# Loading the down weights of the experts from ScalarE's DMA queue instead of SyncE's in a 64-expert mixture layer

### Which function is being tuned?

```python
def expert_block(out, blk):
    tok, wr, e = blk
    rows = xpad[tok]                                              # tokens routed to expert e
    y = (jax.nn.silu(rows @ w_gate[e]) * (rows @ w_up[e])) @ w_down[e]
    return out.at[tok].add((y * wr[:, None]).astype(out.dtype)), None
# w_gate, w_up: (64, 1024, 256) f32; w_down: (64, 256, 1024) f32: 1 MB for each expert and matrix
```

### What was edited?

The down loads from the seventh on (load 6 to load 63) leave SyncE's program, with the waits that stood ahead of them. ScalarE's program gets them: in each block i, after the copy of the next block's rows and ahead of the sigmoid, it reads the expert's number from SBUF and issues the load of every j whose buffer was last used by the down multiplication of block i-2. SyncE keeps the gate and up loads and down loads 0 to 5.

```diff
@@ -470,11 +470,6 @@
             for j in range(NGU, E):
                 sp.wait_ge(gu_mm, LAST_USE[j - NGU] + 1)
                 load_gu(j)
-                if j > NDN:
-                    sp.wait_ge(dn_mm, LAST_USE[j - 1 - NDN] + 1)
-                    load_dn(j - 1)
-            sp.wait_ge(dn_mm, LAST_USE[E - 1 - NDN] + 1)
-            load_dn(E - 1)
             sp.wait_ge(gu_mm, LAST_USE[E - NGU] + 1)
             sp.dma_start(ln2[:, 0:D], row_bcast("ln2_g", 0, D)).then_inc(ld_ln2, 16)
             sp.dma_start(ln2[:, D:2 * D], row_bcast("ln2_b", 0, D)).then_inc(ld_ln2, 16)
@@ -818,8 +813,17 @@
                     nc.scalar.activation(xT[i % 2][:, 512 * g:512 * g + 512], PS[2 + g], ACT.Copy).then_inc(xT_a, 1)
 
             xT_copy(0)
+            def load_dn(j):
+                ex = act.value_load(perm_i[0:1, LOADS[j]:LOADS[j] + 1], min_val=0, max_val=E - 1)
+                act.dma_start(dn_flat[j % NDN].rearrange("p (o n) -> p o n", o=1), down_v[bass.ds(ex, 1)].rearrange("o p n -> p o n")).then_inc(ld_dn[j % NDN], 16)
+
+            act.wait_ge(perm_done, 1)
             for i in range(NB):
                 xT_copy(i + 1)
+                for j in range(NDN, E):
+                    if LAST_USE[j - NDN] == i - 2:
+                        act.wait_ge(dn_mm, i - 1)
+                        load_dn(j)
                 act.wait_ge(gu_mm, i + 1)
                 if i:
                     act.wait_ge(h_done, i)
```

### Where does the old version spend its time?

How to read it: one execution, slowest core, us unless ns; L and a number is a source line. 1 busy time by engine, 2 the same in 40 slices (tenths; PEclk the granted TensorE clock), 3 DMA queues, 4 the chain that set the end, 5 groups by cost and what they waited for, 6 DMA issues and landing times.

```text
span 1133.3 us, 12611 instructions
## 1 busy us (share of the span) xinstructions
PE 1002.0 (88%) x4354; PEld 503.9 (44%) x4355; DVE 472.6 (42%) x1137; ACT 228.1 (20%) x416; POOL 244.0 (22%) x138
## 2 busy tenths in 40 slices
PE   5798877999899897999999999989989899989930
PEld 3344535777544543444444444434434334434410
DVE  0347857777355753332323323213222233223116
ACT  2124435555400211111111111101111111111001
POOL 1036667000000010221222212112111122112113
PEclk9899989999999998999999999989999999999975
DMA  9914434500300477699999999999999769999524
GB/s 363 392 74 157 168 120 189 230 2 1 119 19 38 167 274 292 204 351 379 386 392 374 358 349 395 378 354 363 350 351 363 271 218 390 397 398 383 211 52 191
DMA packets 55910, 296.37 MB, mean 262 GB/s; under 512 B 12066, under 2 KB 12322, under 8 KB 28834
## 3 DMA queue, kind: packets, MB, share of 16 engines
q1 hardware_dynamic: 40292, 259.84, 57.2%
q0 software_dynamic: 14976, 33.59, 11.9%
q10 hardware_dynamic: 576, 2.10, 0.5%
HBM read 280.79 MB, written 35.65 MB: 279 GB/s over the span
## 4 chain that ended last, share of the span: by engine, by line
PE 49%; SPq 18%; DMA 17%; DVE 9%; issue 4%; ACT 2%; POOL 0%; POOLq 0%; DVEq 0%; ACTq 0%
DMA ring<-in_w_up_dram 12%; PE psum L1071 10%; PE psum L1212 7%; SPq L448 6%; SPq L452 6%; PE psum L1077 5%; PE psum L1047 5%; SPq L447 4%; DVE stat L1350 4%; PE psum L937 3%; PE psum L976 3%; PE psum L988 3%; PE psum L1000 3%; PE psum L1230 3%; PE psum L1188 2%
## 5 line engine op out<-in xcount | busy, mean ns | idle before, releaser
L1661 DVE SCALAR_TENSOR_TENSOR pmix<-psum,iw,pmix 128x256 f32<-128x256 f32 x52 | 25.1, 484 | 349.6 <-ACT pmix L826 349.6
L1071 PE MATMUL psum<-ring,lnr 128*128 128x512 f32 x384 | 170.3, 597 | 0.0
L1212 PE MATMUL psum<-ring,lnr 128*64 128x512 f32 x384 | 115.6, 643 | 21.3 <-DMA ring<-in_w_up_dram 18.5
L592 POOL DMA_INDIRECT acc_rows<-xm,sidx x52 | 83.7, 1609 | 141.7 <-DVE xm L1680 74.8
L1071 PEld LDWEIGHTS psum<-ring,lnr 128*128 128x128 f32 x384 | 71.8, 192 | 81.3 <-issue 81.3
L1680 DVE TENSOR_TENSOR xm<-psum,joint 128x1024 f32<-128x1024 f32 x52 | 63.7, 1225 | 98.9 <-PE psum L1077 66.9
L818 ACT ACTIVATE lnr<-psum 128x512 f32<-128x512 f32 x104 | 56.4, 594 | 226.2 <-PE psum L1188 226.2
L546 POOL TENSOR_TENSOR joint<-ring,joint 128x4096 f32<-128x4096 f32 x8 | 72.9, 9117 | 105.9 <-ACT ring L695 105.9
L826 ACT ACTIVATE pmix<-psum 128x256 f32<-128x256 f32 x52 | 20.0, 384 | 355.6 <-PE psum L1071 214.2
L1077 PE MATMUL psum<-kq,vr 128*128 128x512 f32 x160 | 73.4, 601 | 0.0
L1212 PEld LDWEIGHTS psum<-ring,lnr 128*64 128x64 f32 x384 | 36.9, 148 | 76.5 <-issue 73.0
(11 more groups left out here) (251 smaller groups left out, 1437.4 us busy)
## 6 DMA issues: line engine op xcount, KB each, us to landing
ring<-in_w_gate_dram SPq DMA_DIRECT2D x44, 1024.0 KB, 14.6
ring<-in_w_up_dram SPq DMA_DIRECT2D x44, 1024.0 KB, 34.5
kq<-in_w_down_dram SPq DMA_DIRECT2D x31, 1024.0 KB, 32.9
ring<-in_w_down_dram SPq DMA_DIRECT2D x22, 1024.0 KB, 33.6
ring<-in_w_mod_dram SPq DMA_DIRECT2D x8, 2048.0 KB, 7.3
joint<-in_w_down_dram SPq DMA_DIRECT2D x11, 1024.0 KB, 33.3
joint<-in_w_gate_dram SPq DMA_DIRECT2D x10, 1024.0 KB, 15.8
joint<-in_w_up_dram SPq DMA_DIRECT2D x10, 1024.0 KB, 33.6
```

The costliest lines, as they stand in the source:

```text
L592: nc.gpsimd.indirect_dma_start(out=acc_rows, out_offset=bass.IndirectOffsetOnAxis(ap=sidx[:, i % 2:i % 2 + 1], axis=0), in_=ysb[i % 2], in ...
L1071: last = mm(PS[bank].rearrange("p (u f) -> p u f", u=2), lhs(c), w[:, :, c, :], start=(c == 0), stop=(c == DC - 1))
L1212: last = mm(PS[i % 2][r, :].rearrange("p (u f) -> p u f", u=2), x[:, P * c + HALF * h:P * c + HALF * h + HALF], w[h][:, :, c, :], start=(c ...
```

### How long did it take before?

| | |
|---|---|
| time, median of 3 (lowest to highest) | 1136.49 (1135.26 to 1139.13) |
| profiled execution, time / span | 1135.26 / 1133.3 |
| TensorE busy, whole span | 1002.0 (88%) |
| VectorE / ScalarE / GpSimd busy | 472.6 / 228.1 / 244.0 |
| TensorE waits for a weight load, 450 to 1090 | 26.2 (18.5 + 4.9 + 2.8) in 8 waits |
| weight loads' DMA queue, whole span | 259.84 MB, 57.2% of the 16 engines' span |
| queue of the gathers and scatters | 33.59 MB, 11.9% |
| down loads, issue to landing, median | 32.9 to 33.6 |

### What was expected?

TensorE and the DMA engines were taken to bound each other in the expert stage. From 1136.5 us, 8.3 us recovered in the hole and 7 us of added cost gave about 1135 us, range 1122 to 1156.

### What happened to the run time?

Slower: a run takes 0.8% more time than it did.

The changed kernel is slower. Its median is 1144.74 us over 12 runs (1139.41 to 1150.44), against 1135.68 us over 12 runs of the kernel before; the ratio is 1.008, with a 95% interval of 1.0057 to 1.0102. That is 0.8%, about 9 us. The profiled execution has a span of 1144.2 us, 10.9 us more than before.

What follows compares the result with a forecast made beforehand.

Steps and rivals of the forecast that it cites:

- the gain of the sum: Expert stage, idle DMA around 890 to 920 us: down loads 48, 50 and 51 fill it, recovering at most 8.3 us.
- The cost term: Before the hole: early down loads take 2.75 us each from gate and up loads, up to 8 us more TensorE waiting.
- ScalarE issues the loads in its idle time: ScalarE, ahead of the sigmoid: its issues of down loads fit into 5.94 us idle and cost nothing.
- The slower case that was named: Scatters: a third active queue lengthens each by 2 us, the chain paces blocks at about 12.3 us, ending near 1157 us.

### Why was the prediction wrong?

**The main cause.** The kernel became 0.8% slower (1144.74 us against 1135.68) because the down loads, on a queue of their own, no longer keep their place among the gate and up loads. They land in about 11 us instead of 33, up to three loads before the old order would have them, and the gate and up loads of the next blocks land later: in the profiles TensorE's waits for up loads rose from 26.2 to 31.7 us. When the down loads were left on the new queue but issued no earlier than in the block that first uses their expert, the kernel took 1135.72 us, ratio 1.0015 (0.9997 to 1.0033) to the kernel before; with one block of lead, 1140.58 us (1.0051); with no limit, 1144.74 us (1.008). So the cost is the lead that the loads are allowed, not the second queue and not ScalarE's work in issuing them.

**The step that failed: the gain of the sum.** The forecast was 1136.5 - 8.3 + 7 = about 1135 us, with 1 to 2 us of gain left. It took a gain of at most 8.3 us for the hole around 890 to 920 us, where the DMA engines are partly idle while SyncE waits for block 38 to free a gate and up buffer. That term was worth nothing measurable. In the changed kernel the stretch from 890 to 930 us gained only 4 us of DMA time (share 0.71 against 0.61). With three down loads (48, 50 and 51) put into the hole on purpose and all other down loads late, the share rose from 0.68 to 0.88, 8.0 us of DMA time, and the time was 1138.55 us (ratio 1.0021, 1.0003 to 1.0039) against 1135.72 us (1.0015, 0.9997 to 1.0033) without. In the two profiles this removed a wait of 5.2 us for an up load at block 46 and gained 7.2 us up to there; 5.2 us of them were lost again at block 49, where the kernel then waited 3.0 us for an up load and 1.0 us for a gather. DMA time that is recovered moves a wait; it shortens the kernel only if no later wait takes it back. Why block 49 takes it back stays open.

**The cost term was of the right size, but it does not end at the hole.** The forecast charged up to 8 us of TensorE's time ahead of the hole. The trace agrees: at block 17 the changed kernel is 8.8 us behind with three down loads more landed, and at block 35 it is 9.6 us behind. But the gap is not settled in the hole. It falls to 4 us and rises again several times, before the hole (4.4 us at block 23, 4.2 at block 30) as behind it (3.6 us at block 46), and at block 49, the last wait, it is 11.6 us. A net cost near the forecast's 7 to 8 us without the gain of 8.3 us is close to the 9 us measured.

**The last wait is only in part explained.** At block 49 the changed kernel waits 6.3 us for an up load, the kernel before 1.8 us. From 1050 us on the DMA share is 0.51 to 0.56, so the load is not kept waiting by a lack of DMA time alone. The 32 matmuls behind the wait take 10.0 us instead of 7.1, at a granted clock of 0.50 (1.2 GHz) over 1056 to 1062 us. A wait can thus cost more than its length. Over the whole kernel this is small beside the waits: TensorE's busy time grew by 2.2 us.

**What it left out.** DMA time is also lost in new places. At 640 to 670 us the DMA share is 0.75, against 0.93 before; at 855 to 865 us, 0.55 against 0.98. SyncE waits 477.7 us for gate and up buffers in the changed kernel, 116.1 before. The reading that fits is that the down buffers are already full and TensorE, which has just been waiting, has freed no gate and up buffer, so nothing is left to load. The share over 460 to 1040 us comes out at 0.95 against 0.96. This reading is from the traces and was not tested by itself.

**What held.** ScalarE issues the loads in its idle time: its idle time ahead of a sigmoid still ends with TensorE's matmul and is 5.94 us in undisturbed blocks, as before. The bytes did not change, and the DMA engines were at a share of 1.02 and 382 GB/s in the saturated stretch (385 before).

**The slower case that was named** was the scatter chain: a third busy queue lengthens each scatter and the chain sets the pace, near 1157 us (just outside the stated range, which ended at 1156). Its first half happened. Scatters landed in 11.0 us at the median and 14.0 at most (10.3 and 11.5 before), and VectorE waited 80.7 us for them. But with that wait moved behind the work that TensorE needs, it fell to 7.8 us and the kernel still took 1144.53 us (1.0074, 1.0051 to 1.0097). TensorE's end time did not hang on those waits. The time came out slower by another path.

On sharing: the Trainium skill, "DMA: Bandwidth & Descriptors", section "Queues, rings and completion order", says that each DMA engine takes turns between the queue rows that have work, a packet at a time. The trace agrees in effect, though no view shows single packets: at the median a 1 MB down load on the new queue landed in 10.9 us, while the 1 MB up loads in the longer queue took 41.5 us. Its section "Issuing engines are not separate DMA queues" says that starting DMAs from several engines saves only the time to start them. The bandwidth agrees (382 GB/s against 385), but here the second queue also changed which load landed first, and that made the kernel 0.8% slower; the measurement decides.

### What carries over to other kernels?

Where DMA bandwidth is the limit, the order of loads in one queue is itself a schedule: it says which buffer is filled first. Moving one kind of load to a second queue drops that order, and the kind that is alone there is served ahead of its need; if the move is made, issue those loads by when they are needed and not by when their buffer is free. Before counting an idle stretch of the DMA engines as gain, ask which load could go there, what waits for that load, and whether a later wait takes the gain back.

### What did the runs show of the hardware that was not expected?

TensorE stood still for an up load from 1052 to 1056 us at a DMA share of 0.51 and 213 GB/s. The kernel with the wait for scatters moved shows the same (share 0.51, 212 GB/s, TensorE idle), so it was seen in two kernels. Whether single DMA engines still had a backlog while others were free was not examined.

After TensorE had stood still, its matmuls ran slower for some us: the granted clock was 0.63 over 568 to 572 us behind a wait of 2.3 us, and 0.50 over 1056 to 1062 us behind one of 6.3 us. A wait of 1.8 us in the kernel before was followed by a clock of 1.00.

A gather took 10.8 us at the median with a second weight queue and 8.5 us with one, though the DMA share from 540 to 600 us was 1.02 in both. A scatter took 11.0 against 10.3. With the down loads late but still on the new queue, gathers took 10.3 us and scatters 10.8. So the row transfers may lose by the number of busy queues, and not only by how busy the DMA engines are; no run took the two apart.
